# Hybrid mixer layer with SwiGLU FFN: the moving operand of the seven-product chunks read from its last column to its first

## The diff under test

Columns in reversed order.

Destination and moving operand of each of these matmuls are given as views with the column order reversed. Column j of the product still lands in column j of PSUM; the operand is read, and the result written, from column 255 down to column 0. Stationary operands, counts, semaphores and placement are as before.

```diff
-                def product(dst, s, of_h, begin):
+                def product(into, s, of_h, begin):
+
+                    dst = into[:, ::-1]
                     for k in range(KT // 2):
                         at = w_at(c) + s * QUAD + k * P
                         if isinstance(of_h, int):
...
                             r_hi, r_lo = (h[:, of_h[0].start + k, of_h[1]] for h in (f_hi, f_lo))
                         l_hi, l_lo = w_hi[:, at:at + P], w_lo[:, at:at + P]
+                        r_hi, r_lo = r_hi[:, ::-1], r_lo[:, ::-1]
                         mm(dst, l_hi, r_hi, start=begin and k == 0, stop=False, skip_group_check=True)
                         mm(dst, l_hi, r_lo, start=False, stop=False, skip_group_check=True)
                         ins = mm(dst, l_lo, r_hi, start=False, stop=k == KT // 2 - 1, skip_group_check=True)
```

## What the kernel has to compute

```python
h = rms_norm(x, mix_norm)
x = x + hybrid_mixer(h, ...)          # four token mixers, gated and merged
h = rms_norm(x, ffn_norm)
x = x + (silu(h @ w_gate) * (h @ w_up)) @ w_down
```

## The kernel as it stood

| | |
|---|---|
| time, median of 3 runs | 774.07 us (773.85 to 774.11) |
| span of the profiled execution | 772.3 us |
| TensorE matmul busy | 767.1 us, 99% |
| VectorE busy | 564.4 us, 73% |
| ScalarE busy | 392.0 us, 51% |
| TensorE on the chain that ended last | 98% |
| of it on the three matmul lines of `product` | 9% + 9% + 9% |

### Its profile

The page is one execution under the profiler, slowest core; times in us unless marked ns, Lnnn a source line. Parts: engine busy times, 40 slices in busy tenths (PEclk is TensorE's granted clock), DMA queues, the critical chain, the costliest instruction groups (busy, mean ns, idle before and its releaser), DMA issues.

```text
span 772.3 us, 11546 instructions
## 1 busy us (share of the span) xinstructions
PE 767.1 (99%) x4582; PEld 680.1 (88%) x4582; DVE 564.4 (73%) x796; ACT 392.0 (51%) x589; POOL 102.4 (13%) x126
## 2 busy tenths in 40 slices
PE   8999999999999999999999999999999999999998
PEld 8988888888888888888888899999889999999886
DVE  5536988878788965334435799889989888887991
ACT  6645545356573564443334465555544555555430
POOL 7100040457203211211310000000000000000000
PEclk9999999999999999999999999999999999999999
DMA  8362213221223221513234054335073333338202
GB/s 276 105 190 71 93 55 110 84 82 55 69 95 109 68 96 56 218 55 112 107 129 152 20 179 146 101 98 217 0 250 110 106 110 110 109 109 284 98 28 82
DMA packets 66629, 87.72 MB, mean 114 GB/s; under 512 B 1988, under 2 KB 52496, under 8 KB 66576
## 3 DMA queue, kind: packets, MB, share of 16 engines
q1 hardware_dynamic: 65680, 85.86, 34.0%
q0 software_dynamic: 752, 0.99, 0.5%
q10 hardware_dynamic: 144, 0.13, 0.0%
HBM read 81.21 MB, written 4.19 MB: 111 GB/s over the span
## 4 chain that ended last, share of the span: by engine, by line
PE 98%; issue 1%; POOL 1%; ACT 0%; DVE 0%; DVEq 0%; POOLq 0%
PE bank L2054 17%; PE bank L2056 17%; PE bank L2055 17%; PE bank L2499 9%; PE bank L2501 9%; PE bank L2500 9%; PE bank L2564 5%; PE bank L2560 5%; PE bank L2562 5%; PE bank L2327 1%; PE bank L2162 1%; PE bank L2297 1%; PE bank L2286 1%; PE bank L2318 1%; PE bank L2234 1%
## 5 line engine op out<-in xcount | busy, mean ns | idle before, releaser
L2054 PE MATMUL bank<-h_hi,w_hi 128*128 128x512 f32 (+1 forms) x368 | 139.9, 380 | 0.1
L2056 PE MATMUL bank<-h_hi,w_lo 128*128 128x512 f32 (+1 forms) x368 | 138.2, 376 | 0.0
L2055 PE MATMUL bank<-h_lo,w_hi 128*128 128x512 f32 (+1 forms) x368 | 138.1, 375 | 0.0
L1317 DVE TENSOR_TENSOR w_lo<-raw,w_hi 128x2048 fp32r<-128x2048 f32 x36 | 84.8, 2360 | 53.7 <-ACT w_hi L774 45.8
L2499 PE MATMUL bank<-t_hi,w_hi 128*128 128x256 f32 x320 | 89.6, 280 | 0.0
L2501 PE MATMUL bank<-t_hi,w_lo 128*128 128x256 f32 x320 | 89.4, 279 | 0.0
L2500 PE MATMUL bank<-t_lo,w_hi 128*128 128x256 f32 x320 | 89.4, 279 | 0.0
L2056 PEld LDWEIGHTS bank<-h_hi,w_lo 128*128 128x128 f32 x368 | 69.2, 188 | 12.8
L2054 PEld LDWEIGHTS bank<-h_hi,w_hi 128*128 128x128 f32 x368 | 69.2, 188 | 12.5 <-issue 0.4
L2055 PEld LDWEIGHTS bank<-h_lo,w_hi 128*128 128x128 f32 x368 | 69.3, 188 | 12.2
L774 ACT ACTIVATE w_hi<-raw 128x2048 fp32r<-128x2048 f32 x34 | 65.2, 1923 | 15.6 <-PE bank L2056 14.4
(11 more groups left out here) (305 smaller groups left out, 1804.5 us busy)
## 6 DMA issues: line engine op xcount, KB each, us to landing
raw<-in_w_in_dram SPq DMA_DIRECT2D x26, 1024.0 KB, 5.1
raw<-in_w_ffn_gate_dram SPq DMA_DIRECT2D x11, 1024.0 KB, 5.2
raw<-in_w_ffn_up_dram SPq DMA_DIRECT2D x11, 1024.0 KB, 5.2
raw<-in_w_ffn_down_dram SPq DMA_DIRECT2D x7, 1024.0 KB, 4.9
raw<-in_w_branch_dram SPq DMA_DIRECT2D x4, 1024.0 KB, 4.9
raw<-in_w_out_dram SPq DMA_DIRECT2D x4, 1024.0 KB, 4.8
b<-in_w_ffn_down_dram SPq DMA_DIRECT2D x4, 1024.0 KB, 6.7
x_sb<-in_x_dram SPq DMA_DIRECT2D x4, 512.0 KB, 6.2
```

Source lines behind the costliest of these rows:

```text
L1317: vec.tensor_tensor(w_lo[:, at], raw[:, c % 2, 0:n], w_hi[:, at].bitcast(F32), ALU.subtract)\
L2054: mm(dst, l_hi, r_hi, start=start, stop=False)
L2055: mm(dst, l_hi, r_lo, start=False, stop=False)
L2056: return mm(dst, l_lo, r_hi, start=False, stop=stop)
```

## A guess before measuring

The prediction took TensorE to bound the stage and expected 1.5 ns less for each of 1680 matmuls, 2.5 us: 774.1 - 2.5 = 771.6 us, range 765.0 to 777.0.

## Timing with the edit

New time over old: 1.0038, so close to no change.

The changed kernel takes 777.06 us (776.11 to 777.29), against 773.96 us for the kernel before on the same chip: ratio 1.0038, 95% interval 1.0024 to 1.0053. It is about 3 us slower. The profiled execution took 776.11 us, with a span of 774.4 us.

What follows compares the result with a forecast made beforehand.

Steps and rivals of the forecast that it cites:

- What bounds the stage: In the changed stage: TensorE, busy without a gap at clock 1.00, sets the time; VectorE has 9 to 13 us slack.
- The overhead beyond the columns: In each of the stage's 1680 matmuls: 10 to 12 ns are not columns; removing it all would save 18 us.
- a collision of the moving read with the weight load: In the stage's matmuls: suspected as part of the 10 to 12 ns, dependent on addresses and so perhaps on direction.
- f and t to differ by 2 ns: Matmul spacing by moving operand: 119 ns with f, 117 with t; f costing what t does would save 1.4 us.
- the sign: In the 1680 reversed matmuls: 1.5 ns less each, 2.5 us saved, weakly held; faster 0.45, no change 0.30, slower 0.25.
- The counter-case of the prediction: In the reversed matmuls: descending read or PSUM write less smooth, 2 ns more each, 3.4 us, 777.5 us; slower had 0.25.

## Looking back

### Why the prediction was wrong

**The main cause.** Reading the moving operand from its last column to its first costs 1.7 ns more for each of the 1680 matmuls of the stage, 2.8 us, at the places where this kernel keeps its tiles. With the read alone reversed the kernel took 776.66 us, against 773.85 us for the kernel before beside it and 777.06 us for the whole change; with the PSUM write alone reversed it took 773.80 us.

**What bounds the stage** was read rightly. TensorE is full there, 69.00 of 69.00 us, at an unchanged granted clock of 1.00 (the 2.4 GHz level), and what each matmul lost went to the end: 2.8 us in the stage, 3.1 us in the time (interval 1.9 to 4.1).

**The overhead beyond the columns** was read rightly as far as it depends on addresses. The prediction put it at 10 to 12 ns of a 117 to 119 ns spacing, and suspected in part of it a collision of the moving read with the weight load, which depends on addresses. The moving operand is f (blocks of the tokens, 720 matmuls) or t (sums of blocks, 960 matmuls). Moving only what lies behind f by 64 bytes changed the spacing with f from 118.6 to 117.8 ns ascending, and from an alternation of 117.5 and 122.5 ns to an even 120 ns reversed, though f and its PSUM target had not moved. A matmul's weight load lasts 0.19 us in the trace and one starts every 0.12 us, so a load always runs beside a stream; that it is these two reads that collide is the likeliest reading, and not shown. A size was off: the prediction took f and t to differ by 2 ns, from starts rounded to 0.01 us over a few matmuls. Over all of them the difference is 0.8 ns.

The Trainium skill ("TensorE: Matmul & The Clock Gate", Step-by-step: what each phase is for) says that TensorE has two independent SBUF read ports, so that loading the next weights takes no read bandwidth from the running matmul. If the weight load is what the moving read meets, the 0.8 ns by a 64-byte move does not fit a complete independence. The measurement shows the dependence, and not where it arises.

**The step that failed is the sign.** The prediction had no reversed stream to go by, and took it that a reversal would rather lower the overhead, by 1.5 ns for each matmul, 2.5 us, to 771.6 us. That the overhead depends on addresses says nothing of which way a reversal moves it. It rose, by 1.7 ns for each matmul, 2.8 us, to 777.06 us. That the sizes are close is chance, as no row gave the 1.5 ns. The counter-case of the prediction, a less smooth read or PSUM write at 2 ns more for each matmul and 777.5 us, was nearly the outcome, yet the stated range, 765.0 to 777.0 us, ended short of it; and it left open whether the read or the write would cost. It was the read.

**How much is the direction and how much the place** is shown by the mean distance between starts, in ns, by how far the weights lie behind the moving operand (modulo 512 bytes); the differences are taken before rounding:

| weights behind the operand | ascending | reversed | difference |
|---|---|---|---|
| f, 0 bytes | 118.9 | 118.3 | -0.6 |
| f, 128 bytes (as the kernel has it) | 118.6 | 119.7 | +1.1 |
| f, 192 bytes | 117.8 | 120.0 | +2.2 |
| t, 192 bytes (as the kernel has it) | 117.8 | 119.9 | +2.2 |
| t, 320 bytes | 114.2 | 117.8 | +3.6 |

f and t agree within 0.1 ns at the one relation that both were given, 192 bytes, so the relation, and not the tile, sets the spacing. Nor is it the absolute place of the weights: in the run that moved t and the weights together by 64 bytes, t stayed at 117.8 ns ascending. At the kernel's places, 128 and 192, the reversal costs with both operands. At 0 it gains a little, at 320 it costs the most. So there is no fixed price of a reversed read: the price depends on the place too, and why it is positive at three of the four places stays open. With the relations 0 and 320 the reversed kernel took 773.37 us, no longer slower than the kernel before, and the ascending one 770.41 us; the direction still lost 3.0 us, but the place gained more.

**The write** in reverse, alone, has no cost that can be measured (ratio 0.9999, interval 0.9989 to 1.0008).

**What stays open.** Which bits of an address matter, and whether and how the two reads meet, is not shown. Only four relations were run, and each with one width of the moving operand, 256 columns. That it is the weights and no other tile behind f is the likeliest reading, not isolated: the other tiles moved with them. From the second chunk on, the mean of each chunk stays within 0.25 ns, however VectorE's, ScalarE's and the DMA's work falls beside it, which speaks against an effect of their traffic.

### What to carry to other kernels

Where matmuls run back to back and each loads new weights, read the distance between starts, not the durations: here it says 114 to 120 ns for the same matmul. Try the place of the moving operand relative to the weights (64-byte steps, a few relations) before its direction: the place gave 3.4 us of 773.8 us in the better of the two shifts that were run, the direction lost 3 us. Starts that repeat to the nanosecond tell apart what a total leaves unclear: the 64-byte move alone, ascending, was within the scatter of the total (ratio 0.9992, 0.9983 to 1.0002), and plain in the distances (118.6 to 117.8 ns).

### What the runs showed of the hardware that was not expected

- The starts fall into steady patterns: an even 120 ns (t reversed at 192 bytes), 117.5 and 122.5 ns by turns (f reversed at 128), 120, 115 and 118.4 ns in threes (t reversed at 320), 113.0, 113.3 and 113.7 ns (t ascending at 320).
- At one place the pattern differs by what ran before (the first product follows one with f, the fourth and seventh follow one with t): f ascending at 0 bytes runs at 120 ns through the chunk's first product, but at 118.4 ns on average through its fourth and seventh, which start irregularly (112 to 121 ns) and settle at 120 ns only in their last four matmuls.
- A reversed PSUM write is free here, to within the interval: 773.80 us against 773.85 us, ratio 0.9999 (0.9989 to 1.0008).
